# Memory keys and values one phase earlier, cross-attention scores one head ahead

### What does this kernel compute?

```python
def mem_kv(mem, g_mem, w_xk, w_xv):
    b, n = mem.shape[0], mem.shape[1]
    m = rms_norm(mem, g_mem)
    mk = (m @ w_xk).reshape(b, n, N_HEADS_X, X_HEAD_DIM)
    mv = (m @ w_xv).reshape(b, n, N_HEADS_X, X_HEAD_DIM)
    return mk, mv
...
    x = x + jnp.concatenate([o, y_sc], axis=-1) @ w_out
    hq = (rms_norm(x, g_x) @ w_xq).reshape(b, t_len, N_HEADS_X, X_HEAD_DIM)
    s = jnp.einsum('bthd,bmhd->bhtm', hq, mem_k.astype(hq.dtype),
                   preferred_element_type=jnp.float32) * (X_HEAD_DIM ** -0.5)
    p = jax.nn.softmax(s, axis=-1)
    xo = jnp.einsum('bhtm,bmhd->bthd', p.astype(x.dtype), mem_v.astype(x.dtype))
    x = x + xo.reshape(b, t_len, D_MODEL) @ w_xo
    hf = rms_norm(x, g_ffn)
    u_c, new_ffn = causal_dwconv(hf @ w_up, ffn_state, w_ffconv)
    x = x + (jax.nn.silu(u_c) * (hf @ w_gate)) @ w_down
```

### What was edited?

The scratch tiles of the memory phase move from 24 to 50 KB up to 36 to 62 KB of the shared region. The memory phase of the first prompt sequence stays ahead of its phase A; that of every later sequence is emitted in the last tile of the sequence before, between phases B and C, and its weight blocks move in the list accordingly. In cross-attention the scores of head h + 1 are emitted before the exponentials of head h, on banks 4 and 5 or 6 and 7 in turn; the denominator takes a bank from the rotation of 0 to 3 that the outputs use.

```diff
--- before.py
+++ after.py
@@ -359,11 +359,11 @@
     rdens = []
     for i in range(2):
         rdens.append(ov("rden%d" % i, 20 * K + i * 2 * K, 2 * K, F32))
-    mld, mld_b = ov("mld", 24 * K, 8 * K, F32, "p (j c) -> p j c", j=2)
-    mst, mst_b = ov("mst", 32 * K, 8 * K, F32, "p (j c) -> p j c", j=2)
-    mb16, mb16_b = ov("mb16", 40 * K, 4 * K, BF16, "p (j c) -> p j c", j=2)
-    mT, mT_b = ov("mT", 44 * K, 4 * K, BF16, "p (k t) -> p k t", k=8)
-    mkb, mkb_b = ov("mkb", 48 * K, 2 * K, BF16)
+    mld, mld_b = ov("mld", 36 * K, 8 * K, F32, "p (j c) -> p j c", j=2)
+    mst, mst_b = ov("mst", 44 * K, 8 * K, F32, "p (j c) -> p j c", j=2)
+    mb16, mb16_b = ov("mb16", 52 * K, 4 * K, BF16, "p (j c) -> p j c", j=2)
+    mT, mT_b = ov("mT", 56 * K, 4 * K, BF16, "p (k t) -> p k t", k=8)
+    mkb, mkb_b = ov("mkb", 60 * K, 2 * K, BF16)
     gT = ovl[:, 0:11 * K].rearrange("p (k t) -> p k t", k=NFC)
     gT_b3 = [ov("gT%d" % i, i * 8 * K, (8 if i < 2 else 6) * K, BF16)[1] for i in range(3)]
     upb = []
@@ -503,13 +503,20 @@
         tiles = tiles[:phases]
     tiles = [tl] + tiles
 
-    for tl in tiles:
-        if tl.kind == 'p' and tl.first:
+    def hoist_mem(i):
+        tl = tiles[i]
+        return tl.kind == 'p' and tl.last and i + 1 < len(tiles) and tiles[i + 1].kind == 'p'
+
+    first_prompt = [i for i, tl in enumerate(tiles) if tl.kind == 'p'][:1]
+    for i, tl in enumerate(tiles):
+        if first_prompt and i == first_prompt[0]:
             wseq += [('xk', 0), ('xk', 1), ('xv', 0), ('xv', 1)]
         wseq += [('in', 0), ('in', 1), ('in', 2), ('in', 4), ('in', 5), ('in', 3)]
         wseq += [('out', 0), ('out', 1), ('xq', 0), ('xq', 1), ('xo', 0), ('xo', 1)]
-        wseq += [('ug', i) for i in range(11)]
-        wseq += [('dn', i) for i in range(6)]
+        if hoist_mem(i):
+            wseq += [('xk', 0), ('xk', 1), ('xv', 0), ('xv', 1)]
+        wseq += [('ug', i_) for i_ in range(11)]
+        wseq += [('dn', i_) for i_ in range(6)]
 
     mmrot = Rot([0, 1, 2, 3])
     tprot = Rot([4, 5])
@@ -907,20 +914,32 @@
 
     def cross_attn(tl, c0, n):
         scale = 256 ** -0.5
-        for h in range(4):
-            ci = cxs['i']
-            cxs['i'] += 1
-            pts = []
+        stq = {}
+
+        def emit_st(h):
+            ci = cxs['i'] + h
+            lst = []
             for mt in range(2):
-                bk = strot.nxt()
+                bk = 4 + 2 * (ci % 2) + mt
                 o = pb[bk][:, 0:n]
                 P.mm([(o, MKT[:, h * 2 + dd, mt * 128:(mt + 1) * 128], hqT[:, h * 2 + dd, c0:c0 + n], dd == 0, dd == 1)
                       for dd in range(2)], [MKT_b, hqT_b], [pb_b[bk]])
+                lst.append((bk, o))
+            stq[h] = lst
+
+        emit_st(0)
+        for h in range(4):
+            ci = cxs['i'] + h
+            if h + 1 < 4:
+                emit_st(h + 1)
+            pts = []
+            for mt in range(2):
+                bk, o = stq[h][mt]
                 pt, ptb = ptB[(ci % 2) * 2 + mt]
                 P.act(pt[:, 0:n], o, AF.Exp, [pb_b[bk]], [ptb], scale=scale)
                 pts.append((pt, ptb))
             rden, rden_b = rdens[ci % 2]
-            dk = 7
+            dk = xorot.nxt()
             dn = pb[dk][:, 0:n]
             P.mm([(dn, ones[:, :], pts[mt][0][:, 0:n], mt == 0, mt == 1) for mt in range(2)],
                  [pts[0][1], pts[1][1], ident_b], [pb_b[dk]])
@@ -931,6 +950,7 @@
                 P.mm([(o, MV[:, mt, h * 256 + dd * 128:h * 256 + (dd + 1) * 128], pts[mt][0][:, 0:n], mt == 0, mt == 1)
                       for mt in range(2)], [MV_b, pts[0][1], pts[1][1]], [pb_b[bk]])
                 P.tt('dve', xoT[:, h * 2 + dd, c0:c0 + n], o, rden[:, 0:n], ALU.mult, [pb_b[bk], rden_b], [xoT_b])
+        cxs['i'] += 4
 
     ffrot = Rot([0, 1, 2, 3, 4, 5, 6, 7])
 
@@ -1024,13 +1044,16 @@
         xt, xb, xtb = xs_t[i % 2], xsub_b[i % 2], xs_b[i % 2]
         if i + 1 < len(tiles):
             load_x(i + 1)
-        if tl.kind == 'p' and tl.first:
+        if first_prompt and i == first_prompt[0]:
             P.tag = 'mem'
             mem_phase(tl)
         P.tag = 'A_inproj'
         phase_A(tl, xt, xb)
         P.tag = 'B'
         phase_B(tl, xt, xb)
+        if hoist_mem(i):
+            P.tag = 'mem'
+            mem_phase(tiles[i + 1])
         P.tag = 'C_upgate'
         phase_C(tl, xt, xb)
         if i + 1 < len(tiles):
```

### What did one profiled run look like?

One profiled execution on the slowest core, in us unless ns is written; L12 is line 12 of the kernel. 1 busy time (PEld: TensorE's weight loads), 2 busy tenths in 40 slices (PEclk: granted clock), 3 DMA queues, 4 the chain that ended last, 5 costly groups with the idle time before them and its releaser, 6 DMA issues.

```text
span 7030.8 us, 78995 instructions; the slowest of 8 cores (6907.9 to 7030.8 us)
## 1 busy us (share of the span) xinstructions
PE 4770.1 (68%) x25140; PEld 2251.1 (32%) x25140; DVE 2474.7 (35%) x3783; ACT 2412.8 (34%) x5384; POOL 394.2 (6%) x1006
## 2 busy tenths in 40 slices
PE   0221005887778776869796857887877679687977
PEld 0120002333333333334343323333333234343433
DVE  0110002434334243535252424353433345352524
ACT  1121103333343523343435323434344233424352
POOL 2001200000000000000000000000000000000000
PEclk7555556777889887989897978888888789797988
DMA  5644594232315063323233542323231624140415
GB/s 137 114 134 108 129 81 152 78 132 72 138 54 156 34 124 114 114 102 124 87 120 69 93 156 84 126 96 114 90 120 58 130 89 174 48 168 31 162 36 102
DMA packets 259816, 747.44 MB, mean 106 GB/s; under 512 B 111056, under 2 KB 133968, under 8 KB 194256
## 3 DMA queue, kind: packets, MB, share of 16 engines
q1 hardware_dynamic: 235328, 632.28, 33.2%
q0 software_dynamic: 24080, 110.11, 4.5%
HBM read 631.48 MB, written 110.84 MB: 106 GB/s over the span
## 4 chain that ended last, share of the span: by engine, by line
PE 50%; DMA 16%; DVE 11%; ACT 11%; issue 8%; SPq 3%; POOL 1%; DVEq 0%; ACTq 0%; POOLq 0%
PE pacc L111 30%; PE pb L111 15%; ACT sb_ovl L127 5%; DVE sb_ovl L136 3%; DMA sb_cst<-w_up 3%; PE pacc L109 3%; DVE sb_ovl L927 3%; SPq L98 2%; DMA sb_ring<-scr_in 2%; PE pb L122 2%; DVE sb_ovl L145 2%; ACT sb_junk L127 2%; DMA sb_ring<-scr_dn 2%; DMA sb_ring<-scr_ug 2%; DMA y_p<-sb_xs 2%
## 5 line engine op out<-in xcount | busy, mean ns | idle before, releaser
L111 PE MATMUL pacc<-sb_hT,sb_ring 128*128 128x512 bf16 (+1 forms) x5728 | 1339.6, 398 | 388.7 <-ACT sb_ovl L131 214.9
L111 PE MATMUL pacc<-sb_ring,sb_ovl 128*128 128x512 bf16 (+1 forms) x3766 | 927.4, 411 | 142.2 <-DVE sb_ovl L136 70.6
L127 ACT ACTIVATE sb_ovl<-pb 128x512 bf16<-128x512 f32 (+3 forms) x1472 | 684.7, 506 | 724.1 <-PE pb L111 674.5
L111 PEld LDWEIGHTS pacc<-sb_hT,sb_ring 128*128 128x128 bf16 x5728 | 573.8, 105 | 1121.0 <-issue 613.1
L111 PE MATMUL pb<-sb_hT,sb_ring 128*128 128x512 bf16 (+1 forms) x2976 | 660.5, 383 | 99.8 <-ACT sb_ovl L131 75.6
L109 PE MATMUL pacc<-sb_V,sb_ovl 128*128 128x129 bf16 x4352 | 452.8, 259 | 302.0 <-ACT sb_ovl L127 223.1
L111 PEld LDWEIGHTS pacc<-sb_ring,sb_ovl 128*128 128x128 bf16 (+1 forms) x3766 | 389.4, 104 | 669.8 <-issue 319.2
L145 DVE SCALAR_TENSOR_TENSOR sb_ovl<-sb_ovl,sb_wfc 128x512 f32<-128x512 f32 (+1 forms) x748 | 545.6, 729 | 80.9 <-DVE sb_ovl L140 2.3
L127 ACT ACTIVATE sb_ovl<-sb_ovl 128x512 f32<-128x512 f32 (+1 forms) x374 | 227.2, 608 | 903.6 <-DVE sb_ovl L145 903.4
L122 PE MATMUL pb<-sb_ident,sb_ovl 128*128 128x128 bf16 (+1 forms) x1112 | 132.8, 268 | 536.4 <-ACT sb_ovl L127 164.1
L109 PEld LDWEIGHTS pacc<-sb_V,sb_ovl 128*128 128x128 bf16 x4352 | 326.4, 114 | 500.3 <-issue 500.1
(11 more groups left out here) (94 smaller groups left out, 3555.5 us busy)
## 6 DMA issues: line engine op xcount, KB each, us to landing
sb_ring<-scr_ug SPq DMA_DIRECT2D x176, 1024.0 KB, 5.0
sb_ring<-scr_in SPq DMA_DIRECT2D x96, 1024.0 KB, 6.8
sb_ring<-scr_dn SPq DMA_DIRECT2D x96, 1024.0 KB, 5.1
sb_xs<-xp SPq DMA_DIRECT2D x16, 2048.0 KB, 8.7
sb_ring<-scr_out SPq DMA_DIRECT2D x32, 1024.0 KB, 6.2
sb_ring<-scr_xq SPq DMA_DIRECT2D x32, 1024.0 KB, 4.8
sb_ring<-scr_xo SPq DMA_DIRECT2D x32, 1024.0 KB, 5.5
y_p<-sb_xs POOLq DMA_DIRECT2D x16, 2048.0 KB, 7.5
```

The source lines that it names most:

```text
L111: ins = e.matmul(o, l, r, start=st, stop=sp)
L127: self.add('act', lambda e: e.activation(out, in_, func, **kw), rd, wr)
```

### How fast was the old version?

| | value |
|---|---|
| time, median of 2 runs | 6970.44 us (6968.52 to 6972.35) |
| the profiled execution's own time | 7032.36 us |
| span of its slowest core (core 5) | 7030.8 us |
| spans of all cores | 6907.9 to 7030.8 us |
| die 0, median span and mean granted TensorE clock | 6933.3 us, 0.808 |
| die 1, median span and mean granted TensorE clock | 6995.5 us, 0.799 |
| PE busy | 4770.1 us (68%) |
| DVE busy | 2474.7 us (35%) |
| ACT busy | 2412.8 us (34%) |
| POOL busy | 394.2 us (6%) |
| data moved | 747.44 MB, mean 106 GB/s |

### Faster or slower?

New time over old: 0.9854, so faster.

The kernel after took 6885.12 us (median of 12 runs), the kernel before 6998.88 us (median of 10), and the ratio of the comparable runs is 0.9854, 95% interval 0.9826 to 0.9883: 1.5% faster. The interval stands for 82 to 121 us of the 6970.44 us that the forecast started from.

A forecast was written before the change was run, and what follows sets the result against it. TensorE's waiting was taken to bound the sequence boundaries, and VectorE alone to set the pace in cross-attention once changed. Boundaries 43 us plus cross-attention 34 us give 77 off 6970, so 6893 us, range 6845 to 6945.

The forecast's parts named there:

- The idle time at three of four boundaries: Sequence boundary, before the first memory transposes: TensorE's 32.3 us of idle time goes at three of four boundaries.
- What comes back through the norm: Behind the hoisted memory phase: ScalarE starts the norm only after the last memory evacuation, estimated 15 us, 9 us more.
- What comes back through the weights: Next tile's input projection at a boundary: it loses the memory phase's cover and waits 9 us for weights.
- Net per boundary: Sequence boundary: 32 - 9 - 9 = 14 us gained at each, 43 us over three.
- Cross-attention: Head periods fall from 5.8 to VectorE's 5.1 us, with scores ahead and bank 7 free; 34 us over 16 tiles.
- The strongest way to no gain: Whole kernel: a mean granted clock lower by 0.013 costs about 90 us, giving 6983 us; no separate chance given.

### Why was the prediction right?

**The main cause.** The kernel got 1.5% faster mostly because three times TensorE no longer waits some 33 us for the memory rows of the next sequence. Before, their load stood in the queue behind the next x load, which waits for the y store: the store is issued at 5501.12, x at 5508.86 and the memory rows at 5509.76. TensorE's waits ahead of the memory transposes fell from 166.9 to 69.6 us on the same core. With the memory phase moved alone, the slowest core of a die took 6894.7 us against 6941.7 (means over the dies at full clock); with only the load issued early and the phase left in its place it took 6873.2. So the load's place is the cause, and moving the computation with it costs about 20 us of what the load wins. The waits fit that: with the load alone the wait falls to 9.8 us at a boundary, three times 23, and its trace, at a lower clock, shows no growth of the two waits below; with the phase moved the whole wait goes, and those two grow.

**The idle time at three of four boundaries.** It was forecast at 32 us each, and the wait fell by 97.3 / 3 = 32.4 us on core 2, by 34.0 as a mean over the four cores of die 0. Right.

**What comes back through the norm.** The forecast was that the norm after the moved phase can start only behind its last evacuation, at 9 us more per boundary. The waits for the norm's transposes grew by 29.7 us on core 2, 9.9 per boundary, and by 7.8 per boundary as a mean over die 0. Right, at about the size. The exposed stretch itself was estimated at 15 us and took 18.3 at the boundary shown. In the trace the first square of this norm starts at 5307.00, on the heels of ScalarE's last memory copy, though its input had been ready since 5267.84. The Trainium skill says in "TensorE: Matmul & The Clock Gate", under "Architectural detail: the array is 16× 32×32, not 1× 128×128", that ScalarE's queue is strictly first in, first out; the trace agrees. One part I had not named: ScalarE stood idle for 7.20 us within the moved phase until the store of the memory keys had landed, because keys and values share one staging tile. The kernel before has the same wait (5.21 us at its boundary), but there no norm stands behind it. The last memory product ends at 5303.09 and a copy takes 0.58 us, so without this wait the norm could begin some 3 us earlier, an estimate from these rows; that is about the difference between 15 and 18.3. No run took it away.

**What comes back through the weights.** The forecast was that the boundary would now wait like an ordinary tile, 9 us. The waits for the input projection's weights grew from 97.4 to 131.1 us on core 2, 11.2 per boundary, and from 11 to 14 in number; the mean over die 0 is 10.2 per boundary. Right in the pair of traces, at about the size. The run with the memory phase moved alone shows the three more waits (14 against 11 on core 0) but only 10.5 us more there, and 14.5 as a mean over the die, at a lower clock, so the size is less sure than the mechanism.

Net per boundary, from these waits on core 2: (97.3 - 33.7 - 29.7) / 3 = 11.3 us, and 34 us over three. Core 2 is the least of its die: with the means of the four cores it is (102.1 - 30.6 - 23.4) / 3 = 16.0 us, and 48 over three. The run with this part alone gained 47, and the forecast said 43.

**Cross-attention: right in size, wrong about what does it.** The forecast was 34 us, from a head's period falling to VectorE's own 5.1 us, and it gave the credit to scores a head ahead together with the denominator leaving bank 7. The period became 4.99 us, and this part alone gained 28.8 us. The 34 is a little high because it takes 5.8 us from one tile; over all tiles the mean period fell by 0.6 us, from 5.62 to 5.02, which is 29 us for 48 periods. But with one line changed, the denominator's bank, the period was 4.99 us as well, and the gain 29.8 us. The kernel after without the look-ahead took 6852.7 us, and with it 6859.3; cross-attention took 23.03 us a tile in both. The look-ahead did nothing that can be measured: once bank 7 is free, the next head's scores, exponentials and denominator fit beside 3.36 us of reciprocal and 1.38 us of multiplies, and hiding them further only moves TensorE's wait. This is the step of the forecast that failed, and it cost no accuracy because both edits were in the change.

**The clock does not pay it back.** The strongest way to no gain was a mean clock lower by 0.013, priced at 90 us. Four cores of die 0 had 0.807 to 0.809 before and 0.807 to 0.810 after, and gained 79 to 80 us each, against the 77 forecast. The price itself is less sure than it looked, since not every stretch pays it: in cross-attention the granted clock was 0.88 without the look-ahead and 0.78 with it, and the stretch took 23.03 us at either.

**What stays open.** The timed ratio stands for 82 us at least, and a second comparison, in another session, gave 94 us on full-clock dies, more than the 77 forecast and the 76 of the two parts; so the forecast of the gain is low by 5 us or more, and no term was found to be that much too small. The kernel before had dies with slightly lower clocks in the executions compared: in the profiled one, one die had 0.799 and took 6995.5 us, the other 0.808 and 6933.3. Whether that explains the rest was not tested.

### What carries over to other kernels?

Before moving a stage of computation to hide a wait, move only its load: look at what stands ahead of that load in its queue, and whether its destination is free earlier. Here that alone gained more than moving the stage did. And when a loop seems to lack overlap, first look for a buffer that is not in the rotation: one fixed PSUM bank held by a 3.36 us reciprocal was the whole stall between heads, and a look-ahead on top of it only moved the wait. The Trainium skill gives the same order of work in "Perfetto Trace Analysis", under "Optimization Strategy": find the gaps of the engine, find what blocks there, then make that dependency start sooner; the runs here agree, and add that it pays to move as little as possible with it.

### What did the runs show that I had not expected?

- The cores fall into neighbours of which one is slower by some 30 us. In the profile before, cores 0, 2, 5 and 7 waited 97 to 105 us for the input projection's weights and cores 1, 3, 4 and 6 only 56 to 66; core 0 took 6942.0 us and core 1 6907.9. Which of the two is the slower one changes from execution to execution. A wait read from the slowest core is not the wait of every core.
- With the gap of 33 us gone, TensorE's first eight memory products take 1.89 us, at a granted clock of 1.00 (2.4 GHz). Before they took 3.57 us, at a granted clock of 0.50 (1.2 GHz), after 33 us in which TensorE did nothing; the next memory products of that phase had 1.00 again and took 1.89. The Trainium skill gives the spacing of such products as 426.7 ns cold and 215.7 ns warm ("TensorE: Matmul & The Clock Gate", "Wait — 56ns, not 53.3ns?"). The trace agrees with both: at the lower level the products' weight loads start 0.43 us apart, and at the higher one 32 products take 7.07 us and 8 take 1.89, so 24 more cost 5.18 us, 216 ns each.
- In cross-attention VectorE sets the pace, and there the lower granted clock cost nothing: 0.88 without the look-ahead and 0.78 with it, for the same 23.03 us a tile. So a difference in mean clock over the whole span (0.815 against 0.809 there) need not be a difference in time.
- A 2 MB y store that usually lands in 7.6 us took 28.4 us once, in the run with the early load. A load that waits behind it inherits all of that.
